# First attention stage of a diffusion block on eight cores: nine value tiles in each key step, tokens modulated in place, second pair's values begun in head 0

### What is the reference?

```python
shift, scale, gate = split(silu_c @ mod_w[0] + mod_b[0], 3)      # the same with c_ctx for the context
h  = x * (1 + scale) + shift                                     # 1024 tokens
hc = ctx * (1 + cscale) + cshift                                 # 256 context tokens
q, k, v, z = h @ w_q, h @ w_k, h @ w_v, h @ w_z                  # q, k rotated; 8 heads
k_all, v_all = concat(k, kc), concat(v, vc)                      # kc, vc from hc
s = einsum('bhmqd,bhmkd->bhmqk', q, k_all) * ATT_DK ** -0.5      # two maps for each head
p = softmax(s)
o = (p[:, :, 0] - lam * p[:, :, 1]) @ v_all
out = (rms_norm(o, subln_g) * (1 - lambda_init) * silu(z)) @ w_out
x = layer_norm(ALPHA * x + gate * out)
# layer 1: Conformer convolution module, then the same residual norm
```

### What was edited?

- The order of TensorE's first stage: scale(0), scale(1), and then for each kt the key step, nine of the ten value tiles, and scale(kt+2) behind them. Two tiles share a PSUM bank. The tenth tile follows the loop for all kt.
- The token tile x_t has room for all 8 kt, in the same memory as h_lo: tokens are loaded, modulated and split where their low part stays. Before, a ring of 3 tiles held them. The modulation weights of the first stage get a ring of 6, three of them (more_unit) in memory that prob takes later.
- Context sums: GpSimd multiplies into one scratch tile, no longer two in turn.
- VectorE splits the low part of kt 0 and 1 behind their own modulation, that of kt 2 to 6 behind the modulation of the next kt.
- The product of keys with the cosines of head 0 moves from GpSimd to VectorE, and the rotation of the queries ahead of the keys' low part.
- Gates z0 and z1 move ahead of the scores of head 0; the values of the second pair of heads begin in head 0 (two tiles), and their weights are loaded and split one head earlier.

```diff
+FIRST_VALUES = (6, 7, 0, 1)
+Z_EARLY = (6, 7, 6)
...
-    order = []
-    for kt in range(KT):
-        order += [("first", kt, 1), ("first", kt, 0)]
-    order.append(("q", 0))
+    order = [("q", 0)] + [("z", t) for t in range(EARLY_Z - 1)]
     for h in range(1, HEADS):
         order += [("mod", n) for n in late_mods(h)]
-        if h == 1:
-            order.append(("z", 0))
         order.append(("q", h))
         if h == 1:
-            order += [("z", t) for t in range(1, EARLY_Z)]
+            order.append(("z", EARLY_Z - 1))
     order += [("z", t) for t in range(EARLY_Z, HEADS)]
     return order
+def values_due(h):
+    return 1 if h == 1 else h // 2 if h % 2 == 0 and h > 2 else 0
 def kv_order():
-    order = []
-    for p in range(HEADS // 2):
-        order += [("k", 2 * p), ("v", p, 0), ("v", p, 1), ("k", 2 * p + 1)]
+    order = [("k", 0), ("v", 0, 0), ("v", 0, 1), ("k", 1)]
+    for h in range(1, HEADS):
+        if values_due(h):
+            order += [("v", values_due(h), 0), ("v", values_due(h), 1)]
+        if h < HEADS - 1:
+            order.append(("k", h + 1))
...
-    XS = 3
+    FIRST_RING = 2 * RING
+    FIRST_USES = 3
...
+            x_t = Memory(nc, early, "st").sb("x_t", [P, KT, LT])
...
+            more_unit = Memory(nc, early, "st").sb("more_unit", [P, RING, D])
...
-        ctx_product = [straight[:], turned[:, 0:D]]
+        ctx_scratch = straight[:]
...
-            load_unit(("first", kt, 1))
+            load_first(kt, 1)
             if kt == 0:
                 for row, name, came in ((row_c, "c", row_in), (row_ctx, "c_ctx", ctx_in)):
                     sp.dma_start(row, io[name].partition_broadcast(P).rearrange("p a n -> p (a n)")
                                  ).then_inc(came, 16)
-            load_unit(("first", kt, 0))
+            load_first(kt, 0)
             if kt == 0:
                 sp.dma_start(keep.vec[:], io["vec"]).then_inc(const_in, 16)
+            sp.dma_start(x_t[:, kt, :], io["x_t"][kt]).then_inc(x_in[kt], 16)
+            if kt == 0:
                 load_kv(("k", 0))
-            if kt in (1, 3):
-                load_kv(("v", 0, kt // 2))
-            if kt >= XS:
-                sp.wait_ge(h_lo_done, kt - XS + 1)
-            sp.dma_start(xs[:, kt % XS, :], io["x_t"][kt]).then_inc(x_in[kt % XS], 16)
+                load_kv(("v", 0, 0))
+            if kt == 2:
+                load_kv(("v", 0, 1))
         sp.dma_start(h_win[:], io["x_win"]).then_inc(win_in, 16)
         sp.dma_start(lam_in[:], io["lam"].partition_broadcast(P).rearrange("p a b n -> p (a b) n")
                      ).then_inc(lam_in_sem, 16)
-        load_unit(("q", 0))
         load_kv(("k", 1))
         sp.dma_start(rope[:], io["rope"]).then_inc(rope_in, 16)
         sp.dma_start(rope_q[:], io["rope_q"]).then_inc(rope_in, 16)
+        load_unit(("q", 0))
+        for t in range(EARLY_Z - 1):
+            load_unit(("z", t))
         for h in range(1, HEADS):
+            if h == 1:
+                load_kv(("v", 1, 0))
             for n in late_mods(h):
-                if n == late_mods(h)[0] + 2 and h < HEADS - 1:
-                    load_kv(("k", h + 1))
+                if n == late_mods(h)[0] + 2:
+                    if h == 1:
+                        load_kv(("v", 1, 1))
+                    if h < HEADS - 1:
+                        load_kv(("k", h + 1))
                 load_unit(("mod", n))
-            if h == 1:
-                load_unit(("z", 0))
             load_unit(("q", h))
             if h == 1:
-                for t in range(1, EARLY_Z):
-                    load_unit(("z", t))
-            if h % 2 == 1 and h < HEADS - 1:
+                load_unit(("z", EARLY_Z - 1))
+            if h < HEADS - 1 and h > 1 and values_due(h + 1):
                 for half in range(2):
-                    load_kv(("v", (h + 1) // 2, half))
...
+            bank = Z_EARLY[t]
+            if t == 0:
+                pe.wait_ge(v_copied, 2)
+            elif t == 1:
+                pe.wait_ge(v_copied, 3)
+            else:
+                pe.wait_ge(v_copied, 7)
+            window_product(ps[:, bank, 0:WIN], ("z", t), h_win).then_inc(z_ready, 1)
         def scale(kt):
-            wait_unit(pe, ("first", kt, 1))
+            wait_first(pe, kt, 1)
             for n in range(KT):
-                last = nc.tensor.matmul(scale_psum(kt), unit_tile(("first", kt, 1))[:, n * P:(n + 1) * P],
+                last = nc.tensor.matmul(scale_psum(kt), first_tile(kt, 1)[:, n * P:(n + 1) * P],
                                         c_cols[:, n, :], start=n == 0, stop=n == KT - 1)
             last.then_inc(scale_sums, 1)
-        value_banks = (6, 7, 0, 1, 2)
+        def first_value(tile):
+            if tile == KEYT - 1:
+                return ps[:, 2, 0:PAIR], True
+            if tile == KEYT - 2:
+                return ps[:, 5, PAIR:2 * PAIR], False
+            at = tile % 2 * PAIR
+            return ps[:, FIRST_VALUES[tile // 2], at:at + PAIR], tile % 2 == 0
         pe.wait_ge(c_done, 1)
         scale(0)
+        pe.wait_ge(mod_ready, 1)
+        scale(1)
         for kt in range(KT):
-            for ahead in ((1, 2) if kt == 0 else (kt + 2,)):
-                if ahead < KT:
-                    pe.wait_ge(mod_ready, 2 * ahead - 1)
-                    scale(ahead)
             pe.wait_ge(h_hi_done, kt + 1)
             pe.wait_ge(h_lo_done, kt + 1)
             if kt == 0:
                 pe.wait_ge(kv_lo, 1)
+            if kt == KT - 1:
+                value_step(kt, KEYT - 2, *first_value(KEYT - 2))
             last = key_step(kt)
             if kt == KT - 1:
                 last.then_inc(k_ready, 1)
             if kt % 4 == 0:
                 pe.wait_ge(kv_lo, kt // 4 + 2)
-            for tile in range(VHALF - 1):
-                value_step(kt, tile, ps[:, value_banks[tile], 0:PAIR])
+            for tile in range(KEYT - 2 if kt == KT - 1 else KEYT - 1):
+                out, opens = first_value(tile)
+                last = value_step(kt, tile, out, opens)
+            if kt == KT - 1:
+                last.then_inc(v_ready, 5)
+            if kt + 2 < KT:
+                pe.wait_ge(mod_ready, 2 * (kt + 2) - 1)
+                scale(kt + 2)
         pe.wait_ge(mod_ready, 2 * KT)
+        out, opens = first_value(KEYT - 1)
         for kt in range(KT):
-            last = value_step(kt, VHALF - 1, ps[:, value_banks[VHALF - 1], 0:PAIR])
-        last.then_inc(v_ready, 3)
+            last = value_step(kt, KEYT - 1, out, opens)
+        last.then_inc(v_ready, 1)
         pe.wait_ge(set_done, 4)
         queries(0)
-        for f in range(3):
-            values(1, f)
+        early_z(0)
+        early_z(1)
...
-                attend(g, lambda: early_z(0), lambda: early_z(1), lambda: early_z(2))
+                attend(g, lambda: values(2, 0), lambda: early_z(2))
+            elif h == 2:
+                attend(g, lambda: values(2, 1), lambda: values(2, 2))
...
+        split_high(("k", 0))
         for kt in range(KT):
             act.wait_ge(ctx_mul, kt + 1)
-            nc.scalar.activation(ctx_product[kt % 2], ctx_product[kt % 2], ACT.Copy,
-                                 accum_out=shift[:, kt, 1:2]).then_inc(ctx_sums, 1)
-            if kt in (0, 1, 3):
-                split_high(KV[(kt + 1) // 2])
+            nc.scalar.activation(ctx_scratch, ctx_scratch, ACT.Copy, accum_out=shift[:, kt, 1:2]).then_inc(ctx_sums, 1)
             act.wait_ge(mod_ready, 2 * kt + 2)
-            act.wait_ge(x_in[kt % XS], 16 * (kt // XS + 1))
+            act.wait_ge(x_in[kt], 16)
             for a, cols in ((0, slice(0, L)), (1, slice(L, LT))):
-                nc.scalar.activation(xs[:, kt % XS, cols], xs[:, kt % XS, cols], ACT.Identity,
-                                     scale=mod0[:, kt, 1, a:a + 1],
+                nc.scalar.activation(x_t[:, kt, cols], x_t[:, kt, cols], ACT.Identity, scale=mod0[:, kt, 1, a:a + 1],
                                      bias=mod0[:, kt, 0, a:a + 1]).then_inc(h_done, 1)
             act.wait_ge(h_done, 2 * kt + 2)
-            nc.scalar.activation(h_hi[:, kt, :], xs[:, kt % XS, :], ACT.Copy).then_inc(h_hi_done, 1)
+            nc.scalar.activation(h_hi[:, kt, :], x_t[:, kt, :], ACT.Copy).then_inc(h_hi_done, 1)
+            if kt == 0:
+                split_high(("v", 0, 0))
+            if kt == 3:
+                split_high(("v", 0, 1))
         act.wait_ge(lam_sum, 2)
         nc.scalar.activation(lam[:, 2:4], lam[:, 0:2], ACT.Exp).then_inc(lam_exp, 1)
         key_copy(0)
         split_high(("k", 1))
-        act.wait_ge(v_ready, 3)
-        for n, bank in enumerate((6, 7, 0, 1, 2)):
-            last = nc.scalar.activation(v[:, n, :], ps[:, bank, 0:PAIR], ACT.Copy)
-            if n >= 2:
-                last.then_inc(v_copied, 1)
+        act.wait_ge(v_ready, 5)
+        act.wait_ge(shift_sums, KT)
+        first_copy(0)
+        first_copy(1)
+        first_copy(2)
         query_copy(0)
         key_high(0)
```

(160 more changed lines are left out.)

33 lines of the change are left out of this document (15 added, 18 removed).

### Where does the old version spend its time?

One profiled execution on the slowest core, in us unless ns is written; L12 is line 12 of the kernel. 1 busy time (PEld: TensorE's weight loads), 2 busy tenths in 40 slices (PEclk: granted clock), 3 DMA queues, 4 the chain that ended last, 5 costly groups with the idle time before them and its releaser, 6 DMA issues.

```text
span 508.3 us, 8060 instructions; the slowest of 8 cores (501.9 to 508.3 us)
## 1 busy us (share of the span) xinstructions
PE 464.7 (91%) x3230; PEld 430.6 (85%) x3230; DVE 341.2 (67%) x448; ACT 245.9 (48%) x432; POOL 168.2 (33%) x116
## 2 busy tenths in 40 slices
PE   2298989997799989999999999999999999999993
PEld 2288879887789968988988997998998999999992
DVE  0266737578595876879767778776558345899744
ACT  2456854324454453373362473363356416878332
POOL 0766354015051402413501505501302523854123
PEclk9998889999599999999999999999999999999997
DMA  7977793034436213216404034402003995777201
GB/s 189 313 287 261 234 296 113 1 116 175 124 83 207 84 43 124 73 55 222 151 1 161 6 125 180 152 1 84 14 28 99 302 348 218 247 258 247 86 2 41
DMA packets 21204, 73.08 MB, mean 144 GB/s; under 512 B 2736, under 2 KB 4144, under 8 KB 21040
## 3 DMA queue, kind: packets, MB, share of 16 engines
q1 hardware_dynamic: 21168, 72.58, 43.6%
HBM read 72.05 MB, written 0.52 MB: 143 GB/s over the span
## 4 chain that ended last, share of the span: by engine, by line
PE 63%; DVE 13%; issue 8%; DMA 7%; POOL 5%; ACT 3%; SPq 0%; POOLq 0%; ACTq 0%; DVEq 0%
PE keep_ps L1168 16%; PE keep_ps L306 15%; PE keep_ps L297 14%; PE keep_ps L336 6%; PE keep_ps L368 4%; PE keep_ps L314 3%; DMA at_unit<-in_w_shift 3%; DMA at_unit<-in_mod_t 2%; POOL at_straight L777 2%; DVE at_prob L846 2%; DMA at_unit<-in_w_scale 2%; PE keep_ps L357 2%; DVE at_straight L814 2%; POOL at_prob L756 2%; POOL at_turned L777 1%
## 5 line engine op out<-in xcount | busy, mean ns | idle before, releaser
L306 PE MATMUL keep_ps<-at_wv_hi,at_h_hi 128*128 128x256 f32 x320 | 92.8, 290 | 1.1 <-ACT at_v L580 1.1
L306 PE MATMUL keep_ps<-at_wv_lo,at_h_hi 128*128 128x256 f32 x320 | 91.5, 286 | 0.0
L306 PE MATMUL keep_ps<-at_wv_hi,at_h_lo 128*128 128x256 f32 x320 | 91.3, 285 | 0.0
L756 POOL TENSOR_SCALAR at_prob<-at_prob,at_weight 79x1280 f32<-79x1280 f32 x16 | 21.3, 1334 | 164.6 <-DVE at_weight L840 164.2
L627 ACT ACTIVATE at_prob<-keep_ps,at_peak 79x1280 f32<-79x1280 f32 x28 | 37.2, 1327 | 79.1 <-DVE at_peak L831 43.6
L831 DVE TENSOR_REDUCE at_peak<-keep_ps 79x1 f32<-79x1280 f32 x32 | 47.5, 1486 | 39.7 <-PE keep_ps L336 39.7
L306 PEld LDWEIGHTS keep_ps<-at_wv_hi,at_h_hi 128*128 128x128 f32 x320 | 62.2, 194 | 2.1 <-ACT at_v L580 1.3
L306 PEld LDWEIGHTS keep_ps<-at_wv_hi,at_h_lo 128*128 128x128 f32 x320 | 63.0, 197 | 0.0
L306 PEld LDWEIGHTS keep_ps<-at_wv_lo,at_h_hi 128*128 128x128 f32 x320 | 62.1, 194 | 0.0
L297 PE MATMUL keep_ps<-at_h_hi,at_wk_hi 128*128 128x512 f32 (+1 forms) x192 | 49.4, 366 | 5.2 <-DVE at_h_lo L819 5.2
L1168 PE MATMUL keep_ps<-cf_h,cf_unit 128*128 128x158 f32 (+1 forms) x384 | 49.3, 290 | 0.5 <-ACT cf_h L1345 0.5
(11 more groups left out here) (197 smaller groups left out, 919.1 us busy)
## 6 DMA issues: line engine op xcount, KB each, us to landing
cf_unit<-in_w_f SPq DMA_DIRECT2D x40, 512.0 KB, 5.5
at_unit<-in_mod_t SPq DMA_DIRECT2D x32, 512.0 KB, 5.2
at_unit<-in_w_f SPq DMA_DIRECT2D x16, 512.0 KB, 3.7
st_xs<-in_x_t SPq DMA_DIRECT2D x8, 640.0 KB, 6.7
at_unit<-in_w_scale SPq DMA_DIRECT2D x8, 512.0 KB, 6.0
at_unit<-in_w_shift SPq DMA_DIRECT2D x8, 512.0 KB, 4.8
at_kv_raw<-in_w_k SPq DMA_DIRECT2D x8, 512.0 KB, 5.7
at_kv_raw<-in_w_v SPq DMA_DIRECT2D x8, 512.0 KB, 4.9
```

The lines of the kernel that those rows point to most:

```text
L306: last = nc.tensor.matmul(out, h[:, kt, tok], w[:, kt // 4, cols], start=(kt == 0 and part == 0), stop=(kt == KT - 1 and part == 2))
L756: nc.gpsimd.tensor_scalar(prob[0:QROWS, 1 + i, :], prob[0:QROWS, 1 + i, :], weight[0:QROWS, i:i + 1], 1.0, ALU.mult, ALU.mult).then_inc(sc ...
```

### What were the times without the change?

| | |
|---|---|
| time, median of 3 | 509.43 us (509.27 to 521.52) |
| the profiled execution's own time | 510.05 us |
| its span, slowest core (core 3) | 508.3 us (cores 501.9 to 508.3) |
| granted TensorE clock, cores | 0.970 to 0.978 |
| busy: TensorE matmul, VectorE, ScalarE, GpSimd | 91%, 67%, 48%, 33% |
| chain that ended last: PE, DVE, DMA, POOL | 63%, 13%, 7%, 5% |

### What was expected?

It took the first 100 us as bound by loads, then the modulation-to-split chain. Scores near 110 us against 97, less two gates of 2.1, left 9 us lost; head 1 returned 4: about 5 us longer, 514 us, range 503 to 521.

### Faster or slower?

The kernel now needs 8.2% more time.

The changed kernel takes 554.36 us (median of 4 runs, 553.24 to 554.78), against 509.58 us before: slower, ratio 1.082 (95% interval 1.066 to 1.098). Two further executions took 547.84 and 566.12 us. Medians here are over all runs of a kernel; ratios and their intervals leave out those that a lower clock of one die prolonged most.

A forecast was written before the change was run, and what follows sets the result against it.

The forecast's parts named there:

- one mechanism: First stage: VectorE's split waits for the modulation needing scale(kt+1), so TensorE idles five times for 2.3 us.
- two credits: Two gates of 2.1 us already done before head 0, and 4 us counted for two value tiles gone from head 1.
- this wait: Ahead of key steps 2 to 6: an add, the 0.56 us add and the 1.49 us split, 2.3 us in all.
- 1.5 us for the clock behind each: First stage: after each of five gaps, matmuls restart slowly until the clock is back, losing near 1.5 us each.
- the rest of the first stage: First key step at about 24 us, first step 11.5, seven steps of 7; keys ready near 97, scores near 110.
- a first step of 11.5 us at a low clock: First stage: the first key step with its scale takes 11.5 us at the low clock, starting at 24 us.
- their rotation and split: Between keys and scores of head 0: less work now covers these, so they take about 13 us.
- gates made early: Ahead of the scores of head 0: two gates of 2.1 us are already done, leaving 9 us lost.
- rid of two value tiles: Head 1: two value tiles of about 6 us in all are gone, of which 4 us is counted as gain.

### Why was the prediction wrong?

It forecast 514 us, 5 us more than before. The kernel took 554.4 us, 45 us more. The direction was right and one mechanism was right; the size was off by a factor of nine. Some 28 us of the loss are on every core: 22 to 23 before the first scores, where the forecast had 13, and up to 5 in head 1. Another 18 us come, in the profiled execution, on two cores with a granted clock of 0.81. The forecast had no term for that clock, the largest it missed, and it took 8 us off for two credits that came to nothing.

**The main cause.** It is shown for the part before the first scores. In the first stage TensorE makes scale(kt+1) immediately ahead of step kt, and VectorE splits the tokens of step kt only behind the modulation that this scale gives. So each step from 2 to 6 starts with a wait: an add of 0.22 us, another, and a split of 1.49 us, 1.93 us in all with what lies between, and 4.11 us ahead of step 3. The clock stays below full behind these waits, at 0.83 on average from 70 to 100 us. With the split of each kt made directly behind its own modulation, the first scores came 10.1 us earlier on average (109.6 against 120.9 us on core 0). With the order of the scale alone put into the kernel before, that kernel went from 510.0 to 524.4 us. The prediction named this wait and sized it well, at 2.3 us five times and 1.5 us for the clock behind each.

**The first mis-sized term: the rest of the first stage, 9 us too short.** The prediction had step 1 start at 35.5 us, after a first step of 11.5 us at a low clock. That step took 8.1 us of work, and then TensorE waited 5.77 us, so step 1 started at 38.1 us on core 3. In the kernel before it had started at 37.7 us: the step that began 5 us earlier brought nothing. The wait ahead of step 3 was 2.2 us longer than the rest. The chain of waits puts the one ahead of step 1 down to GpSimd, which splits the value weights before it makes the context product of kt 1, and to an add that took 2.42 us. With the split of each kt made at once, waits of 5.76 and 5.80 us were still there, ahead of steps 1 and 4 (core 3). What another order on GpSimd would give was not tried. The keys were ready at 102.9 us, not 97, and their rotation and split took 15.6 us, not 13. The scores began at 118.5 us on core 3, forecast 110, before 97. TensorE stood idle for the last 3.68 of the 15.6 us: the value tiles that had covered this stretch were now made ahead of the keys.

**The second: gates made early are no credit.** The prediction took 4.3 us off because two gates were already made before head 0. Head 0 lasted 41.5 us, as before (41.6). Two value tiles, 5.7 us of matmuls, took the place of these gates in head 0, and the prediction had no term for them there.

**The third: head 1 grew.** The prediction gave 4 us back because head 1 was rid of two value tiles. It lasted 44.5 us instead of 39.8 on core 4 (44.9 instead of 42.9 on core 3). The three tiles left there share one PSUM bank, and the copy that frees it stands behind the splits of queries and keys: TensorE waited 8.59 us. With that copy moved ahead of the queries, and nothing else, the head lasted 41.3 us (44.7 without, on core 0), and the longest wait in it was 3.10 us. The prediction read the values as removable work and did not follow who frees their bank.

**The fourth: the clock of 0.81.** Cores 2 and 3 had it for some 160 us in the profiled execution, and two of their heads took 45.0 us instead of 39.6. On core 3 the time from the start of head 2 to the end grew by 18.3 us (551.3 - 207.2 against 508.3 - 182.5). No term of the prediction allowed for it: the kernel before had 1.00 on all eight cores from 150 to 400 us. In a run of the kernel with the early copy in which no core had it, the time was 532.5 us; with the split at once as well, 520.9 us. So it is real time of this result, and the kernel would be slower, and outside the range of 503 to 521 us, without it. The Trainium skill, in "TensorE: Matmul & The Clock Gate", section "Seeing it yourself", describes a peak-current limit at 13/16 of the clock, 81.2%, that takes a whole die once three of its cores run dense matmuls. The level agrees with the 0.81 here. The extent agrees only at times: with the split made at once, one run of 578.4 us had all four cores of a die at a mean of 0.80 to 0.83. In the profiled execution, though, it took cores 2 and 3 and left 0 and 1 of their die alone, and the kernel before ran eight cores at 1.00.

What brings it is open. That it starts with the common stop in head 1 is refuted, since without that stop pairs of cores had it from 100 and from 120 us on. That it hangs on nine value tiles in a step could not be tested on the chip where it tells: the runs with five tiles fell on two other chips, on which the kernel before too had a mean clock of mostly 0.91 to 0.94 and took 526 to 527 us. On the first chip neither the kernel before (7 runs) nor the same with the scale behind the key step (4 runs) had a core below 0.95, and the changed kernel with one or both of the two edits had such cores in 14 of 16 runs.

**The nine value tiles in a step.** This headline of the change was not shown to cost anything. With five tiles in each step and the rest as changed, on a chip where the changed kernel took 553.7 us, the kernel took 560.8 us: the steps stayed 10.1 us apart and the granted clock fell from 0.83 to 0.67. Nine against five tiles with the split made at once, on the chip where cores kept the full clock, was not measured.

The split at once and the early copy together still left 520.9 us at best, against 510.0 us. Of these 11 us the waits for GpSimd in the first stage are a likely part: ahead of steps 1 and 4 they came to 11.6 us with the split at once, where all such waits of the kernel before came to 5.2 us. The 3.7 us of idle time ahead of the first scores are another. Both are read from the traces, and no run tried either.

### What carries over to other kernels?

When a producer is moved behind the work that it used to run ahead of, follow what else stands behind it in the other engines' order: here one add and one split, tied to a sum for the next step, put a wait of 2 us ahead of most steps and a slower clock behind it. Work taken out of a stage is no credit until it is clear what was put in its place and that TensorE, not a chain through the other engines, ends that stage. A tile moved into another bank needs a look at who frees the bank. Before a gain of some per cent is booked on eight cores, look at each core's clock, since one pair at 0.81 set the time of the profiled execution here.

### What did the runs show of the hardware?

A tiny operation of VectorE with its inputs in SBUF can take as long as GpSimd's running product. VectorE's rows of core 3 (the last is the same sum with GpSimd idle), then GpSimd's:

```profile
24.03 3.40 DVE L916 SCALAR_TENSOR_TENSOR at_v<-st_more_unit,at_row_c 128x1024 f32<-128x1024 f32 x1
...
27.35 0.21 DVE L923 TENSOR_SCALAR at_mod<-keep_ps,keep_vec 128x2 f32<-128x2 f32 x1
30.97 2.40 DVE L927 TENSOR_SCALAR at_mod<-at_shift,keep_vec 128x2 f32<-128x2 f32 x1 [3.40 <-ACT at_straight L757]
...
49.46 1.22 DVE L916 SCALAR_TENSOR_TENSOR at_v<-st_more_unit,at_row_c 128x1024 f32<-128x1024 f32 x1
```

```profile
26.30 3.38 POOL L862 TENSOR_TENSOR at_straight<-st_more_unit,at_v 128x1024 f32<-128x1024 f32 x1
31.00 2.34 POOL L862 TENSOR_TENSOR at_straight<-st_more_unit,at_v 128x1024 f32<-128x1024 f32 x1 [1.32 <-ACT at_straight L757]
```

The add of 128x2 numbers at 30.97 us takes 2.40 us, and ends with GpSimd's product at 33.3 us; with GpSimd idle it takes 0.22 us. The add at 27.35 us, which reads one input from PSUM (keep_ps), takes 0.21 us while GpSimd's product from 26.30 us runs. The sum of 128x1024 takes 3.40 us instead of 1.22. The Trainium skill, in "SBUF — State Buffer", section "SBUF: two separate sides", calls the pair of ports that both engines use an exclusive lock for the whole instruction, not a shared bandwidth; the trace agrees with it.

The granted clock of 0.81 took cores 2 and 3 in one profiled execution, and 2 and 3 as well as 6 and 7 in another, for about 100 to 170 us each time, while other cores of the same die had 1.00. Chips differed by 3% on the same kernel: 510.0 us on one, 527.2 and 525.6 us on two others, where the kernel before had a mean granted clock of mostly 0.91 to 0.94 and not 0.97.
